# Cross-attention scores in fp32 replaced by three fp32r products of high and low parts

## The edit

ScalarE, as it empties a bank of keys or queries, writes fp32r values (the high parts) where it wrote fp32. VectorE reads the same bank again, subtracts the high part and writes the low part as fp32r, and counts this in a new semaphore, `cross_lo`. A unit's scores become six fp32r matmuls (high by high, low by high, high by low, for two halves of the head) in place of two fp32 ones. TensorE waits for `cross_lo` before it reuses a bank and before it reads the parts. The low parts take buffers that are free at that point.

```diff
--- before.py
+++ after.py
@@ -109,6 +109,8 @@
         cst = sb("cst", [P, 1288])
         pos = sb("pos", [P, S], I32)
         colv = sb("colv", [P, NCOLS])
+        with nc.sbuf_tensor("rgw_parts", [P, TILE], F32R) as rgw_parts:
+            pass
         rgw_sb = sb("rgw_sb", [P, 8, P])
         gB = sb("gB", [P, D])
         maskd = sb("maskd", [P, TT * 512], BF16)
@@ -117,6 +119,8 @@
 
 
         with nc.sbuf_tensor("work", [P, 16384], F32) as work:
+            pass
+        with nc.sbuf_tensor("work_parts", [P, 16384], F32R) as work_parts:
             pass
         forms = sb("forms", [P, 16, S], F32R)
         sb("work_rest", [P, 8192])
@@ -186,6 +190,7 @@
         hid_ready = sem("hid_ready")
         h_tile = sem("h_tile")
         head_done = sem("head_done")
+        cross_lo = sem("cross_lo")
         act_step = sem("act_step")
         dve_step = sem("dve_step")
         pe_step = sem("pe_step")
@@ -338,9 +343,12 @@
         ra, rt, rh = wk(8704), wk(9216), wk(9728)
 
         xmem = wk(12288, 2048).rearrange("p (t n) -> p t n", t=2)
-        def xk(m): return wk(4096 + 256 * m, 256)
+        def xk_hi(m): return work_parts[:, 4096 + 256 * m:4352 + 256 * m]
+        def xk_lo(m): return rgw_parts[:, 256 * m:256 * m + 256] if m < 4 else \
+            work_parts[:, 11776 + 256 * m:12032 + 256 * m]
         xv = wk(6144, 2048).rearrange("p (t n) -> p t n", t=2)
-        def xq(m): return wk(8192 + 512 * m)
+        def xq_hi(m): return work_parts[:, 8192 + 512 * m:8704 + 512 * m]
+        def xq_lo(m): return work_parts[:, 512 * m:512 * m + 512]
         def xsm(k): return wk(14336 + 256 * (k % 3), 256)
         def xpt(k): return wk(12288 + 256 * (k % 2), 256)
 
@@ -1000,6 +1008,8 @@
                 def unit_scores(n):
                     if "tile" in units[n]:
                         pe.wait_ge(lin_evac, units[n]["tile"])
+                    if "low" in units[n]:
+                        pe.wait_ge(cross_lo, units[n]["low"])
                     if "turned" in units[n]:
                         pe.wait_ge(aux_taken, units[n]["turned"])
                     if units[n].get("keys") is not None:
@@ -1126,7 +1136,10 @@
             def cross(l, u0):
                 name = f"x{l}"
                 b, L0 = BASE[name], LIN[name]
+                lo0 = 16 * l
                 for m in range(8):
+                    if m > 1:
+                        pe.wait_ge(cross_lo, lo0 + m - 1)
                     feature_tile(b + m, slot_of(b + m), m % 2, L0 + m, width=MEM, at=MEM,
                                  first_u=u0 if m == 0 else None)
                 pe.wait_ge(y_copied, c.get("out"))
@@ -1146,14 +1159,21 @@
                 half_tiles(n, 1, u0, QUERY)
                 def tiles(at):
                     for m in ((4, 5), (6,), (7,))[at]:
+                        if m > 5:
+                            pe.wait_ge(cross_lo, lo0 + 8 + m - 1)
                         feature_tile(n + m, slot_of(n + m), m % 2, L0 + 8 + m)
                     if at == 0:
-                        pe.wait_ge(lin_evac, L0 + 8 + 4)
+                        pe.wait_ge(cross_lo, lo0 + 8 + 4)
 
                 n = b + 16
-                attend(name, [dict(scores=[(PS[:, SB0 + n % 2, 0:MEM], xq(2 * h + m)[:, n * P:(n + 1) * P],
-                                            xk(2 * h + m), m == 0, m == 1) for m in range(2)],
-                                   tile=L0 + 8 + 2 * h + 2,
+                def products(h, n):
+
+                    ns, out = slice(n * P, (n + 1) * P), PS[:, SB0 + n % 2, 0:MEM]
+                    pairs = [(q(m)[:, ns], k(m)) for m in (2 * h, 2 * h + 1)
+                             for q, k in ((xq_hi, xk_hi), (xq_lo, xk_hi), (xq_hi, xk_lo))]
+                    return [(out, q, k, i == 0, i == 5) for i, (q, k) in enumerate(pairs)]
+
+                attend(name, [dict(scores=products(h, n), low=lo0 + 8 + 2 * h + 2,
                                    probs=[xsm(4 * h + n)[:, m * P:(m + 1) * P] for m in range(2)],
                                    y_before=Y0[name] + 4 * h + n - 1,
                                    values=[(PS[:, o_bank(n), d * P:(d + 1) * P],
@@ -1807,7 +1827,7 @@
                 b = BASE[name]
                 for m in range(8):
                     split_g(b + m + 3)
-                    take(b + m, xk(m), m % 2, width=MEM)
+                    take(b + m, xk_hi(m), m % 2, width=MEM)
                 c.add("bank", 2)
                 act.wait_ge(h_tile, c.add("h", TT))
                 for t in range(TT):
@@ -1823,7 +1843,7 @@
                 for m in range(8):
                     if m:
                         split_g(b + 16 + m + 3)
-                    take(b + 16 + m, xq(m), QUERY[m] if m < 4 else m % 2)
+                    take(b + 16 + m, xq_hi(m), QUERY[m] if m < 4 else m % 2)
                     if l == 0 and m == 5:
                         act.wait_ge(dve_step, 5)
                         nc.scalar.activation(ssin, ssin, ACT.Sin)
@@ -2616,6 +2636,18 @@
             def cross(l):
                 name = f"x{l}"
                 b = BASE[name]
+
+                def low_part(dst, hi, bank, tiles):
+
+                    dve.wait_ge(lin_evac, LIN[name] + tiles)
+                    v.tensor_tensor(dst, PS[:, bank, 0:dst.shape[-1]], hi.bitcast(F32), ALU.subtract)\
+                        .then_inc(cross_lo, 1)
+
+                def query_lo(m):
+                    low_part(xq_lo(m), xq_hi(m), QUERY[m] if m < 4 else m % 2, 8 + m + 1)
+
+                for m in range(8):
+                    low_part(xk_lo(m), xk_hi(m), m % 2, m + 1)
                 norm_rows(H, range(2))
                 for nb in range(2):
                     for t in range(2):
@@ -2642,7 +2674,10 @@
                     v.tensor_copy(F[:, 2 * h:2 * h + 2, n * P:(n + 1) * P],
                                   PS[:, o_bank(k), 0:256].rearrange("p (d n) -> p d n", d=2)).then_inc(y_taken, 1)
 
+                for m in range(6):
+                    query_lo(m)
                 mx(0)
+                query_lo(6)
                 for k in range(16):
                     if k < 15:
                         mx(k + 1)
@@ -2650,6 +2685,8 @@
                     v.reciprocal(rdn(k)[:, 0:1], den(k)[:, 0:1])
                     step()
                     v.tensor_scalar(xsm(k), xsm(k), rdn(k)[:, 0:1], None, ALU.mult).then_inc(probs_ready, 1)
+                    if k == 0:
+                        query_lo(7)
                     if k >= 2:
                         result(k - 2)
                     if k in (8, 9, 12, 13):
```

## The program it belongs to

```python
def memory_cross_attention(u, mem, g_mem, w_q, w_kv, w_o):
    B, S, _ = u.shape
    M = mem.shape[1]
    q = (u @ w_q).reshape(B, S, X_HEADS, X_HD)
    kv = (rms_norm(mem, g_mem) @ w_kv).reshape(B, M, 2, X_HEADS, X_HD)
    k, v = kv[:, :, 0], kv[:, :, 1]
    s = jnp.einsum('bshd,bmhd->bhsm', q, k).astype(jnp.float32) * (X_HD ** -0.5)
    p = jax.nn.softmax(s, axis=-1)
    o = jnp.einsum('bhsm,bmhd->bshd', p.astype(v.dtype), v).reshape(B, S, D_MODEL)
    return o @ w_o
```

## Baseline

| What | Value |
|---|---|
| Time, median of 3 runs | 2352.15 us (2350.76 to 2353.95) |
| Span of the profiled execution | 2348.8 us |
| TensorE matmul busy | 2307.0 us (98%) |
| TensorE weight load busy | 1906.9 us (81%) |
| VectorE busy | 1454.6 us (62%) |
| ScalarE busy | 1213.6 us (52%) |
| GpSimd busy | 1201.3 us (51%) |

### Profiler output for the unedited kernel

How to read it: one execution, slowest core, us unless ns; L and a number is a source line. 1 busy time by engine, 2 the same in 40 slices (tenths; PEclk the granted TensorE clock), 3 DMA queues, 4 the chain that set the end, 5 groups by cost and what they waited for, 6 DMA issues and landing times.

```text
span 2348.8 us, 38915 instructions
## 1 busy us (share of the span) xinstructions
PE 2307.0 (98%) x13186; PEld 1906.9 (81%) x13186; DVE 1454.6 (62%) x2444; ACT 1213.6 (52%) x2606; POOL 1201.3 (51%) x834
## 2 busy tenths in 40 slices
PE   8999999999999999999999999999999999999998
PEld 7888787787877778778898988888766988988886
DVE  6555556545567776673454566787685514657686
ACT  5343334344655555654644754554576734645453
POOL 4444344442443334533662478786422742587885
PEclk9999999999999999999999999999999999999999
DMA  5333233331332222222431223232223431232231
GB/s 195 119 95 102 94 104 102 101 97 62 135 108 90 85 68 81 85 72 78 165 123 62 92 81 130 86 112 95 90 69 104 140 103 55 90 117 99 99 108 72
DMA packets 126555, 232.84 MB, mean 99 GB/s; under 512 B 17200, under 2 KB 17456, under 8 KB 126384
## 3 DMA queue, kind: packets, MB, share of 16 engines
q1 hardware_dynamic: 123536, 220.08, 28.1%
q10 hardware_dynamic: 2848, 10.49, 1.3%
HBM read 208.48 MB, written 2.10 MB: 90 GB/s over the span
## 4 chain that ended last, share of the span: by engine, by line
PE 63%; issue 18%; POOL 10%; DVE 5%; ACT 2%; DVEq 1%; ACTq 1%; POOLq 0%; DMA 0%
PE PS L604 55%; POOL wl L563 8%; PE PS L661 3%; PE PS L673 3%; POOL w L563 2%; PE PS L668 1%; PE PS L628 1%; DVE H L2094 1%; DVEq L1975 1%; DVE work L2127 0%; DVE ul L2084 0%; ACT work L1357 0%; DVEq L2128 0%; DVE work L2008 0%; ACT wh L1333 0%
## 5 line engine op out<-in xcount | busy, mean ns | idle before, releaser
L563 POOL TENSOR_TENSOR wl<-raw,wh 128x512 fp32r<-128x512 f32 x502 | 718.7, 1456 | 853.6 <-ACT wh L1333 458.0
L604 PE MATMUL PS<-uh,wh 128*128 128x512 f32 (+1 forms) x2088 | 763.3, 366 | 2.5 <-DVE ul L2027 0.9
L604 PE MATMUL PS<-uh,wl 128*128 128x512 f32 (+1 forms) x2088 | 747.2, 358 | 0.0
L604 PE MATMUL PS<-ul,wh 128*128 128x512 f32 (+1 forms) x2088 | 746.4, 357 | 0.0
L604 PEld LDWEIGHTS PS<-uh,wh 128*128 128x128 f32 x2088 | 395.7, 189 | 80.4 <-issue 14.8
L604 PEld LDWEIGHTS PS<-uh,wl 128*128 128x128 f32 x2088 | 395.4, 189 | 58.8
L604 PEld LDWEIGHTS PS<-ul,wh 128*128 128x128 f32 x2088 | 396.0, 190 | 53.5 <-issue 0.5
L563 POOL TENSOR_TENSOR wl<-diagonals,wh 128x512 fp32r<-128x512 f32 x212 | 295.8, 1420 | 181.0 <-ACT wh L1333 141.0
L1497 ACT ACTIVATE work<-PS 128x512 f32<-128x512 f32 (+1 forms) x152 | 87.4, 575 | 334.2 <-PE PS L604 256.4
L604 PE MATMUL PS<-wh,forms 128*128 128x512 f32 x784 | 241.4, 389 | 0.0
L1333 ACT ACTIVATE wh<-raw 128x512 fp32r<-128x512 f32 x312 | 178.7, 622 | 95.6 <-PE PS L604 86.0
(11 more groups left out here) (267 smaller groups left out, 3447.8 us busy)
## 6 DMA issues: line engine op xcount, KB each, us to landing
raw<-tiles_dram SPq DMA_DIRECT2D x534, 256.0 KB, 2.6
diagonals<-tiles_dram SPq DMA_DIRECT2D x212, 256.0 KB, 2.9
work<-work SPq DMA_DIRECT2D x296, 64.0 KB, 2.0
gB<-post_dram ACTq DMA_DIRECT2D x8, 512.0 KB, 3.8
H<-x_dram SPq DMA_DIRECT2D x4, 512.0 KB, 5.4
H<-x_dram ACTq DMA_DIRECT2D x4, 512.0 KB, 4.6
work<-mem_dram ACTq DMA_DIRECT2D x2, 1024.0 KB, 7.1
out_dram<-H ACTq DMA_DIRECT2D x4, 512.0 KB, 2.7
```

The costliest lines, as they stand in the source:

```text
L563: nc.gpsimd.tensor_tensor(w_of(wl, slot)[:, hc], src[:, hc], w_of(wh, slot)[:, hc].bitcast(F32), ALU.subtract).then_inc(lo_ready, 1)
L604: last = nc.tensor.matmul(out, a, b, start=start and m == 0, stop=stop and m == 2, skip_group_check=goes_on)
```

## Expected

The prediction took TensorE, 98% busy over the span, to set the pace. Scores saved 4.8 us, key-tile waits added 5.6 and query subtractions 1.6: +2.4 us, giving 2354.6 us, range 2350.5 to 2358.5.

## Measured

About level: a run takes 0.25% more time than it did.

The changed kernel takes 2357.24 us, median of 13 runs (2354.06 to 2361.51), against 2352.15 us for the kernel before, median of 13 (2349.37 to 2354.09). The medians differ by 5.1 us; the ratio over all runs is 1.0025, with a 95% interval of 1.0017 to 1.0033, so the changed kernel is slower, clear of noise, by about 0.2%. The profiled execution has a span of 2353.1 us, 4.3 us more than before.

A forecast was written before the change was run, and what follows sets the result against it.

The forecast's parts named there:

- six products are cheaper than two fp32 matmuls, by 0.15 us a unit: Attention scores: six 256-column products take 0.72 us instead of 0.87, saving 0.15 us for each of 32 units, 4.8 us.
- TensorE would wait about 2.8 us before key tile 2 in both layers: Key tiles: TensorE waits for VectorE, still finishing the stage before, to subtract key tile 0; 5.6 us over both layers.
- the wait costs only its own length: Key tiles: the sum counted 5.6 us for the waits before tile 2 and nothing for a slower clock behind them.
- the last query's subtraction and VectorE's smaller room in the loop would cost 0.8 us a layer: Attention loop: last query's subtraction sits ahead of a maximum as the loop fills, VectorE has less room; 1.6 us in all.
- VectorE might become the limit of the whole loop, at about 2359 us: Attention loop, strongest way to slower: VectorE's subtractions cost full time, the saving vanishes; slower by over 0.2% given 0.18.

## Review

### Why the prediction was right, and where its sum fell short

The predicted 2354.6 us lay 2.6 us under the measured 2357.24 us; the range to 2358.5 us held it. The forecast rise was 2.4 us and the measured one 5.1 us. The prediction gave 0.77 to a change within 0.2% and 0.18 to a kernel slower by more than that; the ratio of 1.0025 lies on the side it thought less likely, and its interval, 1.0017 to 1.0033, does not settle which of the two it is. The main cause of the loss is that TensorE has to wait before key tile 2 of each layer for a subtraction that VectorE can't start yet, and runs at half clock behind that idle time: together 4.4 us a layer, 8.8 us in all. With the key tiles spread over four PSUM banks, so that this wait disappears and all else stays, the kernel took 2348.68 us, less than the 2352.38 us of the kernel before beside it.

- **That six products are cheaper than two fp32 matmuls, by 0.15 us a unit: the right size, in part by luck.** A steady unit of the loop shrank from 1.98 to 1.82 us. But the six products took 0.79 us and not the foreseen 0.72 us, only 0.08 us less than the fp32 matmuls; the other half came from the values behind the transposes (0.81 us against 0.90 us), which the prediction did not count.
- **That TensorE would wait about 2.8 us before key tile 2 in both layers: right.** It waited 3.20 and 2.90 us, 2.94 and 2.90 us more than before. VectorE takes its instructions in order, and the first subtraction stands behind the additions into H, although ScalarE had emptied the bank 2.5 us earlier. The Trainium skill, page "TensorE: Matmul & The Clock Gate", section "Architectural detail: the array is 16× 32×32, not 1× 128×128", calls the queue of VectorE strictly first in, first out; this trace agrees, with the subtraction at 1151.74 right behind the addition that began at 1149.94 and took 1.88 us.
- **That the wait costs only its own length: wrong, and this is the step that failed.** The sum took 5.6 us for the key tiles and put nothing, without a reason, for the clock behind the wait; they cost 8.84 us. Behind the wait the granted clock was 0.50 (1.2 GHz) for about 3.3 us, and products started every 0.21 us instead of 0.12 us: 1.47 and 1.53 us more. With the wait filled by 24 products that nobody reads, the clock stayed at 1.00 (2.4 GHz) and the key tiles took 1.40 and 1.45 us less; the kernel took 2353.80 us. The Trainium skill, page "TensorE: Matmul & The Clock Gate", section "HAM oscillation — how this bites in real kernels", tells of a kernel in which TensorE waits some 3 to 5 us for DMA in every round and starts each next burst at half clock. Of the six unfilled waits seen here, of 2.90 to 3.20 us, three agree; behind two the clock fell 0.7 and 1.5 us after TensorE resumed, and behind one, of 3.19 us, it did not fall.
- **That the last query's subtraction and VectorE's smaller room in the loop would cost 0.8 us a layer: shown in part, and too small.** The saving of a steady unit, 0.155 us on average, would be 2.48 us over the 16 units of a layer, but the units got only 0.99 and 1.26 us shorter, so 1.49 and 1.22 us were lost. The first transposes that wait for VectorE's division lost 1.03 and 0.68 us more than before, those at the end of the loop 0.30 and 0.38 us: 1.33 and 1.06 us a layer. The remaining 0.16 us is a difference and was not traced further. With the last query's subtraction moved out of the loop's start, 0.55 and 0.50 us came back; no run isolated the rest.
- **That VectorE might become the limit of the whole loop, at about 2359 us: it did not,** although the measured time lies as near to that figure as to the forecast. In the steady part TensorE steps every 1.82 us without a wait; VectorE delays the loop's ends, and two steps at the end of the second layer, where it worked without a pause, took 1.99 us. With only the keys split, so that VectorE had nothing more to do in the loop, the kernel took 2360.00 us.

The terms as measured give -4.96 (32 units of 0.155 us) + 8.84 + 2.71 = +6.6 us for the two stages, where the sum had -4.8 + 5.6 + 1.6 = +2.4 us: 3.2 of the 4.2 us between them lie in the key tiles, 3.0 of these in the clock. The medians moved by 5.1 us, and the ratio's interval runs from 4.0 to 7.8 us, so the difference between 5.1 and 6.6 us is not settled.

### What to carry to other kernels

When a second engine gets a share in emptying a bank, look at what that engine is doing at the moment when the first banks fill, not at its busy share: VectorE was 62% busy over the span of the kernel before, and about 3 us late where it counted. Four PSUM banks in place of two at the start of such a chain took the wait away here at no cost in work. A wait that leaves TensorE idle for some 3 us should be priced at up to twice its length, unless something can run in it: in these profiles the clock behind it added between 0 and 2.6 us.

### What the runs showed of the hardware

- The price of the clock behind the same wait is not a constant: 1.47 and 1.53 us in the changed kernel, 1.5 us in both layers with only the keys split, but there it began 1.5 and 0.7 us after TensorE resumed, and 0 and 2.6 us in the run with the last query's subtraction moved. The instructions of the key tiles were the same in these kernels and the waits the same to 0.01 us, so nothing that they do differently there sets it. What does stays open.
- Half clock does not show in the busy share. PE reads 3.19 of 3.20 us busy in the stretch at 0.50; only the start times, the length of a row (0.41 us instead of 0.28 us) and the column of the clock tell it.
- One VectorE instruction, the scaling of a row of H (128x1024), took 6.41 us in the kernel before and 1.77 us in the changed kernel. In the kernel before GpSimd ran its subtractions without a pause at that time; in the changed kernel it had idled 2.19 us just ahead of it, waiting for ScalarE. The Trainium skill, page "SBUF — State Buffer", section "Terms", says that VectorE and GpSimd share a pair of SBUF ports, held by one of them for a whole instruction while the other is blocked; a wait for the ports would fit, but 6.41 us is about five of GpSimd's subtractions of 1.27 us each and not one, and no run isolated it. It moved nothing: the stretch from the value tiles to the first scores took 59.55 us in both kernels. The rows, first of the kernel before, then of the changed kernel:

```profile
1170.44 6.41 DVE L2008 TENSOR_SCALAR work<-H,stat 128x1024 f32<-128x1024 f32 x1
```

```profile
1174.15 1.77 DVE L2028 TENSOR_SCALAR work<-H,stat 128x1024 f32<-128x1024 f32 x1
```
